# Super tiles of 8, 7 and 6 blocks, the sample's cache in free columns, and scores in one batch of four a block

**Profile.** How to read it: one execution, slowest core, us unless ns; L and a number is a source line. 1 busy time by engine, 2 the same in 40 slices (tenths; PEclk the granted TensorE clock), 3 DMA queues, 4 the chain that set the end, 5 groups by cost and what they waited for, 6 DMA issues and landing times.

```text
span 2975.0 us, 56153 instructions; the slowest of 8 cores (2961.8 to 2975.0 us)
## 1 busy us (share of the span) xinstructions
PE 2868.8 (96%) x18236; PEld 1566.3 (53%) x18236; DVE 1298.4 (44%) x2691; ACT 1154.7 (39%) x2198; POOL 1302.7 (44%) x1370
## 2 busy tenths in 40 slices
PE   7999999988899999999999999999999999999999
PEld 3566576654455555554555555455555555554554
DVE  4524535343353255245325523552464246325533
ACT  5325335342542263245225322532452254226321
POOL 3633535444273355337334542443364336334542
PEclk9999999999999999999999999999999999999999
DMA  9655666889955355434534645744444453535442
GB/s 180 115 100 95 111 109 115 151 145 176 168 102 103 65 93 116 89 68 100 108 72 86 128 92 122 149 95 83 82 82 99 81 103 69 103 72 97 84 91 65
DMA packets 72567, 309.53 MB, mean 104 GB/s; under 512 B 17120, under 2 KB 31456, under 8 KB 42976
## 3 DMA queue, kind: packets, MB, share of 16 engines
q0 software_dynamic: 45024, 263.34, 50.5%
q1 hardware_dynamic: 27264, 42.61, 4.8%
HBM read 557.96 MB, written 19.15 MB: 194 GB/s over the span
## 4 chain that ended last, share of the span: by engine, by line
PE 86%; DVE 3%; issue 3%; DMA 3%; ACT 2%; POOL 2%; DVEq 0%; ACTq 0%; SPq 0%; POOLq 0%
PE ps L865 51%; PE ps L1038 13%; PE ps L1051 8%; PE ps L1006 4%; PE ps L969 4%; PE ps L928 1%; DMA home<-biasall 1%; PE ps L959 1%; PE ps L904 1%; DMA ring<-wp 1%; DVE xnT L1213 1%; POOL bt L1463 1%; PE ps L879 1%; DVE tmp L1199 1%; PE ps L1017 1%
## 5 line engine op out<-in xcount | busy, mean ns | idle before, releaser
L865 PE MATMUL ps<-xnT,ring 128*128 128x384 bf16 (+5 forms) x9888 | 1884.0, 337 | 39.5 <-DVE MBR L1365 14.9
L865 PEld LDWEIGHTS ps<-xnT,ring 128*128 128x128 bf16 x9888 | 925.4, 98 | 815.7 <-issue 111.1
L1373 DVE SCALAR_TENSOR_TENSOR tmp<-tmp,ps 128x384 f32<-128x384 f32 (+3 forms) x552 | 321.2, 583 | 843.0 <-ACT tmp L1181 573.5
L1181 ACT ACTIVATE tmp<-ps,BGH 128x384 f32<-128x384 f32 (+3 forms) x552 | 333.6, 604 | 830.6 <-PE ps L865 817.8
L1521 POOL TENSOR_TENSOR tmp<-tmp 128x384 f32<-128x384 f32 (+3 forms) x184 | 193.0, 1049 | 526.6 <-DVE tmp L1373 526.5
L1463 POOL TENSOR_TENSOR bt<-PA,home 128x512 bf16<-128x512 f32 x296 | 368.5, 1270 | 98.8 <-ACT PA L1124 77.1
L1400 POOL DMA_DIRECT2D ring<-wp x240 | 136.5, 569 | 414.2 <-PE ps L893 223.0
L1521 POOL TENSOR_TENSOR MBR<-tmp 128x384 bf16<-128x384 f32 (+3 forms) x184 | 194.0, 1054 | 200.2 <-DVE tmp L1373 198.2
L1051 PE MATMUL ps<-MBR,ring 128*128 128x384 bf16 (+3 forms) x1472 | 263.1, 338 | 2.8 <-POOL MBR L1521 2.7
L1065 ACT ACTIVATE tmp<-ps 128x384 f32<-128x384 f32 (+3 forms) x200 | 99.4, 497 | 344.6 <-PE ps L865 341.2
L1051 PEld LDWEIGHTS ps<-MBR,ring 128*128 128x128 bf16 x1472 | 141.3, 98 | 117.8 <-issue 3.7
(11 more groups left out here) (112 smaller groups left out, 2412.9 us busy)
## 6 DMA issues: line engine op xcount, KB each, us to landing
ring<-wp POOLq DMA_DIRECT2D x132, 1024.0 KB, 8.9
ring<-wp POOLq DMA_DIRECT2D x96, 1152.0 KB, 9.2
ring<-wp POOLq DMA_DIRECT2D x12, 512.0 KB, 5.1
home<-xp SPq DMA_DIRECT2D x32, 192.0 KB, 9.8
yp<-tmp SPq DMA_DIRECT2D x32, 192.0 KB, 4.6
home<-xp SPq DMA_DIRECT2D x16, 256.0 KB, 12.0
home<-biasall SPq DMA_DIRECT2D x4, 1024.0 KB, 25.0
sko<-ck SPq DMA_DIRECT2D x4, 960.0 KB, 6.3
```

The costliest lines, as they stand in the source:

```text
L865: mm = pe.matmul(out, w[:, k, c0:c0 + nc_], xnT[:, k, cols], start=(k == 0), stop=(k == NCH - 1))
L1181: act.activation(TMPS[tg.index][:, 0:tl.n], PSB[psg.index][:, 0:tl.n], AF.Tanh, bias=BGH[:, bcol:bcol + 1], scale=0.5).then_inc(up("tgh", ...
L1373: dve.scalar_tensor_tensor(tg[:, 0:n], tg[:, 0:n], 1.0, PSB[it["psa"].index][:, 0:n], op0=ALU.add, op1=ALU.mult).then_inc(up("tg", key), 1)
```

**Starting point.**

| what | value |
|---|---|
| time, median of 3 | 2972.82 us |
| profiled execution, its own time | 2976.64 us |
| profiled execution, span of the slowest core | 2975.0 us |
| TensorE (PE) busy | 2868.8 us, 96% |
| VectorE (DVE), ScalarE (ACT), GpSimd (POOL) busy | 44%, 39%, 44% |
| DMA queue of the weights, share of 16 engines | 50.5% |
| granted TensorE clock, 8 cores | 0.993 to 0.995 |
| PE in the chain of waits that ended last | 86% |

**Reference program.**

```python
def reference(x_prompt, x_sample, cache_k, cache_v, state_conv, ...):
    for l in range(DEPTH):                       # 4 layers
        ...
        q, k, v, z_a, gate_b, conv_in, z_b, u, v_c, z_c, gates = _mixer_inputs(yp, p)
        y_a = _attn_prompt(q, k, v, sinks[l])    # window 128, 8 q heads on 2 kv heads
        conv_out, conv_last = _causal_conv(zeros, conv_in, conv_w[l])
        y_c = _spatial_gate(u, v_c, w_spatial[l], b_spatial[l])
        ...
        yp = _merge(yp, y_a, gate_b * conv_out, y_c, z_a, z_b, z_c, gates, p)
        q, k, v, z_a, gate_b, conv_in, z_b, u, v_c, z_c, gates = _mixer_inputs(ys, p)
        y_a, new_k, new_v = _attn_sample(q, k, v, cache_k[l], cache_v[l], sinks[l])
        ...                                      # same steps for the sample

def _mixer_inputs(x, p):
    xn = _rmsnorm(x, p["norm_w"])
    h = jnp.einsum("btd,de->bte", xn, p["w_in"]) # 1024 -> 7936 columns, split
    ...
def _sink_attend(q, k, v, dist, valid, sinks):
    ...
    e = jnp.exp(s - mx)
    prob = e / (e.sum(axis=-1, keepdims=True) + jnp.exp(sink - mx))
    return jnp.einsum("...kgqs,...skd->...qkgd", prob.astype(v.dtype), v)

def _merge(x, y_a, y_b, y_c, z_a, z_b, z_c, gates, p):
    a = jnp.einsum("bte,ed->btd", jax.nn.silu(z_a) * y_a, p["w_out_a"])
    b = jnp.einsum("bte,ed->btd", jax.nn.silu(z_b) * y_b, p["w_out_b"])
    c = jnp.einsum("bte,ed->btd", jax.nn.silu(z_c) * y_c, p["w_out_c"])
    m = gates[:, :, 0] * a + gates[:, :, 1] * b + gates[:, :, 2] * c
    return x + jnp.einsum("btd,de->bte", m, p["w_o"])
```

**Change tried.** The blocks are divided 8, 7 and 6 (with S) instead of 7, 7 and 7, and the shared buffers become 1024 columns wide. In layer 3 of the first super tile, where only the second tile is left, that tile is worked as two tiles of two blocks. The homes change sizes and roles. The sample's cached keys and values, which had two buffers of their own, go into the columns 768 to 1023 of xnT, PB and PC, which the last super tile doesn't use. In the last two super tiles, the four score matmuls of a block are one step, its scores and outputs take turns in four common banks, and its outputs come six and seven long steps later instead of three and four. The denominators over the sample's cache are one matmul of 256 columns instead of 16 of 16 columns. The four gate projections of S count as one long step.

```diff
 STS = [
-    [[0, 1, 2, 3], [4, 5, 6]],
-    [[7, 8, 9, 10], [11, 12, 13]],
-    [[14, 15, 16], [17, 18, 19, "S"]],
+    [[0, 1, 2, 3], [4, 5, 6, 7]],
+    [[8, 9, 10], [11, 12, 13, 14]],
+    [[15, 16, 17], [18, 19, "S"]],
 ]
-STW = 896
-HOME = [(0, 1, 2), (0, 2, 1), (1, 0, 2)]
-BIAS_AFTER = {(0, 1): (5,), (1, 1): (3, 7)}
+STW = 1024
+SPARE = 768
+HOME = [(0, 1, 2), (2, 0, 1), (1, 2, 0)]
+HOME_BLOCKS = (4, 4, 3)
+BIAS_AFTER = {(0, 2): (3,), (1, 1): (3, 7)}
+PARTS = {(0, 3): {1: [[4, 5], [6, 7]]}}
...
     psum_score = Ring(range(4, 6), banks)
     psum_att = Ring(range(6, 8), banks)
+    psum_block = Ring(range(4, 8), banks)
...
                 keep = [i for i, gb in enumerate(tl.blocks) if gb == "S" or gb >= least]
-                if keep:
-                    lst.append(Tile(tl.t, tl.c0 + 128 * keep[0], tl.blocks[keep[0]:]))
+                parts = PARTS.get((si, l), {}).get(tl.t, [tl.blocks[keep[0]:]] if keep else [])
+                for t, blocks in enumerate(parts, tl.t):
+                    lst.append(Tile(t, tl.c0 + 128 * tl.blocks.index(blocks[0]), blocks))
...
-                scored = [Item(h=h, **about) for h in range(2)]
+                scored = [Item(halves=halves, **about) for halves in (((0, 1),) if together else ((0,), (1,)))]
                 outs = [Item(kv=kv, **about) for kv in range(2)]
+                scores_in, outs_in = (psum_block, psum_block) if together else (psum_score, psum_att)
...
-                return [(scores(0), []), (scores(1), [out(0), out(1)])]
+                steps_of = [(scores(it), []) for it in scored]
+                steps_of[-1][1].extend([out(0), out(1)])
+                return steps_of
...
+            together = si > 0
...
                     for k, out in enumerate(atts[begun][1]):
-                        weave.after(3 + k, out)
+                        weave.after((6 if together else 3) + k, out)
...
-                            weave.long(step)
+                            weave.long(step, counts=c == 3)
...
-        HOMES = [sb("home0", [128, NCH, 512], F32), sb("home1", [128, NCH, 384], F32), sb("home2", [128, NCH, 512], F32)]
+        HOMES = [sb("home%d" % i, [128, NCH, 128 * n], F32) for i, n in enumerate(HOME_BLOCKS)]
...
-        CV = sb("CV", [128, NSEQ, 128], BF16)[:]
...
-        CKT = sb("CKT", [128, NSEQ, 128], BF16)
...
+        def cache_k(nn):
+            return xnT[:, nn // 2, SPARE + nn % 2 * 128:SPARE + nn % 2 * 128 + 128]
+
+        def cache_v(nn):
+            return (PB, PC)[nn // 8][:, nn % 4, SPARE + nn % 8 // 4 * 128:SPARE + nn % 8 // 4 * 128 + 128]
...
                         for par in range(2):
                             tp = dict(tile_position=(0, 64)) if par == 1 else {}
-                            for which in range(2):
-                                oap = pso[64 * par:64 * par + 64, 256 * which:256 * which + 256].rearrange("p (c q) -> p c q", c=2)
-                                pe.matmul(oap, Ve[:, slot + 1, kv, 0:64] if which == 0 else ONESB[:, 0:64], new[:, par::2, :],
-                                          start=True, stop=False, skip_group_check=True, **tp)
-                                for nn in range(NSEQ):
-                                    mm = pe.matmul(oap[:, :, nn * TS:(nn + 1) * TS], CV[:, nn, pr] if which == 0 else ONESB[:, 0:64],
-                                                   old[:, nn, par::2, :], start=False, stop=(nn == NSEQ - 1), skip_group_check=True, **tp)
+                            sums = pso[64 * par:64 * par + 64, 256:512]
+                            pe.matmul(sums.rearrange("p (c q) -> p c q", c=2), ONESB[:, 0:64], new[:, par::2, :],
+                                      start=True, stop=False, skip_group_check=True, **tp)
+                            pe.matmul(sums.rearrange("p (c n t) -> p n c t", c=2, t=TS), ONESB[:, 0:64], old[:, :, par::2, :],
+                                      start=False, stop=True, skip_group_check=True, **tp)
+                            oap = pso[64 * par:64 * par + 64, 0:256].rearrange("p (c q) -> p c q", c=2)
+                            pe.matmul(oap, Ve[:, slot + 1, kv, 0:64], new[:, par::2, :], start=True, stop=False, skip_group_check=True, **tp)
+                            for nn in range(NSEQ):
+                                mm = pe.matmul(oap[:, :, nn * TS:(nn + 1) * TS], cache_v(nn)[:, pr], old[:, nn, par::2, :],
+                                               start=False, stop=(nn == NSEQ - 1), skip_group_check=True, **tp)
...
                 elif what == "cache":
                     l = it["l"]
                     q.wait_ge(*free(it["ck"]))
-                    pool.dma_start(out=CKT[:], in_=ckt_d[l]).then_inc(up("ck", l, 16), 16)
+                    q.wait_ge(*at("ps", it["gates"]))
+                    pool.dma_start(out=xnT[:, :, SPARE:STW], in_=ckt_d[l].rearrange("p (k r) j -> p k (r j)", r=2)).then_inc(up("ck", l, 16), 16)
                     q.wait_ge(*free(it["cv"]))
-                    pool.dma_start(out=CV, in_=cv_d[l].rearrange("n j f -> j n f")).then_inc(up("cv", l, 16), 16)
+                    for n in range(0, NSEQ, 4):
+                        dst = (PB, PC)[n // 8][:, :, SPARE + n % 8 // 4 * 128:SPARE + n % 8 // 4 * 128 + 128]
+                        pool.dma_start(out=dst, in_=cv_d[l, n:n + 4].rearrange("c j f -> j c f")).then_inc(up("cv", l if n == NSEQ - 4 else (l, n), 16), 16)
```

More of the change, by code:

```diff
@@ L40, with behind @@
 STS = [
-    [[0, 1, 2, 3], [4, 5, 6]],
-    [[7, 8, 9, 10], [11, 12, 13]],
-    [[14, 15, 16], [17, 18, 19, "S"]],
-]
-STW = 896
-HOME = [(0, 1, 2), (0, 2, 1), (1, 0, 2)]
-BIAS_AFTER = {(0, 1): (5,), (1, 1): (3, 7)}
+    [[0, 1, 2, 3], [4, 5, 6, 7]],
+    [[8, 9, 10], [11, 12, 13, 14]],
+    [[15, 16, 17], [18, 19, "S"]],
+]
+STW = 1024
[4 more added lines that the diff above has]
+PARTS = {(0, 3): {1: [[4, 5], [6, 7]]}}
 GROUPS = [(0, 1, 2, 3), (4, 5), (6,), (7,)]
 def home(si, t):
-    return HOME[si][t]
+    return HOME[si][min(t, 1)]
+def behind(si, l, t):
+    return 1 if (si, l) in PARTS and t == 2 else t
 class Slot:
@@ L143, in after, with long @@
         self.later.append((self.i + lag, len(self.later), step, tag))
-    def long(self, step):
+    def long(self, step, counts=True):
         step()
+        if not counts:
+            return
         self.i += 1
@@ L303, in order_of_work @@
                 it["cv"] = cv_slot = cvs.take()
+                it["gates"] = now["gates"]
                 do("cache", it)
@@ L375, in att_steps, with scores @@
                 about = dict(si=si, l=l, tl=tl, bi=bi, gb=gb, bc=bc, slot=bc // 128, first=si == 0 and gb == first_out)
-                scored = [Item(h=h, **about) for h in range(2)]
+                scored = [Item(halves=halves, **about) for halves in (((0, 1),) if together else ((0,), (1,)))]
                 outs = [Item(kv=kv, **about) for kv in range(2)]
-                def scores(h):
+                scores_in, outs_in = (psum_block, psum_block) if together else (psum_score, psum_att)
+                def scores(it):
                     def step():
-                        it = scored[h]
-                        for kv in range(2):
[L383 to L388, removed]
+                        for h in it["halves"]:
+                            for kv in range(2):
+                                x = "%d%d" % (kv, h)
+                                it["sc" + x] = scores_in.take()
+                                it["sc" + x].until = ("ex", (si, l, gb, kv, h))
+                        for kv in range(2):
+                            for h in it["halves"]:
+                                x = "%d%d" % (kv, h)
+                                it["ex" + x] = exs.take()
+                                it["ex" + x].until = ("pt", (si, l, gb, kv, h))
+                                it["pt" + x] = bts.take()
+                                outs[kv]["pt%d" % h] = it["pt" + x]
                         do("att_scores", it)
@@ L394, in step @@
                         it = outs[kv]
-                        it["pso"] = now["att"] = psum_att.take()
+                        it["pso"] = now["att"] = outs_in.take()
                         it["pso"].until = ("ya", (si, l, gb, kv))
@@ L627, in order_of_work @@
                     for tn in tiles_at(si, l + 1)[0]:
-                        if tn.t == tl.t:
+                        if behind(si, l + 1, tn.t) == tl.t:
                             follow(si, l + 1, tn, lambda c: c + 1, lambda i: GROUPS[i][-1] + (5 if i == 0 else 4 if i == 1 else 3), NCH + 2, NCH + 3)
@@ L798, in name_of @@
             return names[key] if key in names else key
+        def cache_k(nn):
+            return xnT[:, nn // 2, SPARE + nn % 2 * 128:SPARE + nn % 2 * 128 + 128]
+        def cache_v(nn):
+            return (PB, PC)[nn // 8][:, nn % 4, SPARE + nn % 8 // 4 * 128:SPARE + nn % 8 // 4 * 128 + 128]
         def x_of(si, tl, c):
-            c0 = tl.c0 - tiles_of(si)[tl.t].c0
+            c0 = tl.c0 - tiles_of(si)[min(tl.t, 1)].c0
```

(41 more changed lines are left out.)

**Predicted.** TensorE was taken as the bound, busy for 2868.8 of 2975.0 us. The terms +15 - 6 - 15 - 4 - 5 + 2 summed to -13 us, giving 2960 us, between 2943 and 2978.

**Outcome.** About level: a run takes 0.5% more time than it did.

The changed kernel takes 2987.97 us (median of 4 runs, 2983.07 to 2992.59) against 2973.02 us before (4 runs): the ratio is 1.005, with a 95% interval of 1.0038 to 1.0062, so it is slower by about 15 us. The forecast was 2960 us, faster. The profiled execution spans 2985.3 us on the slowest core.

What follows compares the result with a forecast made beforehand.

Steps and rivals of the forecast that it cites:

- batches of four scores with a lag of six: Last two super tiles: batching should take about 5 us of score and output waits away, an estimate.
- the 7.9 and 2.2 us: Waits read from the profile to estimate the batch's 5 us; 7.9 is first scores behind the turn awaiting exponentials.
- the 15 us of idle time at the turn: Layer 3 of the first super tile and the turn behind it: some 15 us of TensorE idle time should return.
- The sentence on the other side: Strongest way to slower: gaps stay, sharing four banks makes scores wait for outputs; about 2984 us; slower by over 0.2%: 0.16.
- its time of 2984 us: Time if the gaps stay: 15 - 6 + 2 leaves about 2984 us.
- one 512-wide pass traded for two 256-wide ones: All layers, one more tile of 584 matmuls: 584 x (0.259 - 0.234), about 15 us added.
- the denominators, 6 us: 256 denominator matmuls of 16 columns, 10.4 us, become 16 more of 256, about 4.4 us: minus 6 us.
- two tiles, a fourth block per weight load and an earlier bias load: First super tile's layer 3 and the turn: some 15 us of idle time returned, 4 us by the clock.
- the 2 us forecast for the start: Start of the kernel: a wider second tile costs perhaps 2 us.
- the missing gain of 19 us: Layer 3 of the first super tile and the turn: 15 us of idle time and 4 us by the clock.

**Why the prediction was wrong.**

**The outcome and its main cause.** The kernel became slower by 15 us because the batch of four scores, in the last super tile, makes the scores wait for banks: 15.1 us of such waits stand there, and none without the batch. With the batch taken out and all else kept, the kernel took 2967.8 us, 0.24% less than the kernel before, and the last super tile 950.2 us instead of 971.8. With the batch alone on the old division it was no slower (ratio 0.9992). So it is neither part but their meeting. Which feature of the new last super tile makes the difference is in part argued. Its six blocks in two tiles of three give long steps of 1.3 us only (eight matmuls of 384 columns in 1.46 us, of which the last's tail overlaps with what follows: (1.46 - 0.326) / 7 = 0.162 us each), where the old one had steps of 1.3 and 1.7 us, while GpSimd's four products of a batch take 4.9 us in one run as before. Beginning the batches every four long steps instead of every four or five, as on the old division, gave back 7.8 us of the 21.6, mostly by the clock; narrower or wider tiles alone weren't tried. How the delay travels is seen in the trace. GpSimd begins its products late, since the product ahead of them waits for VectorE, and three buffers for four exponentials pass this on: the fourth exponential holds ScalarE, the convolution's copy behind it holds VectorE, VectorE's division behind that holds the bank, and PE stands 2.3 us and then runs for 3.4 us at half the clock, two to four times in the last super tile, by core. A fourth buffer alone took 14.4 us of the 21.6 away.

**The step that failed: that batches of four scores with a lag of six would save about 5 us of waits.** In the changed kernel the batch cost 21.6 us in the last super tile and left the second as it was (1076.0 us with it, 1077.0 without). It brought 20.9 us of waits of the scores on the output product, and there was hardly anything to save: without the batch, the outputs of the last two super tiles wait 0.9 us for GpSimd's products on the new division. On the old division the batch did shorten the second and third super tiles, by 5.6 and 4.3 us, but not by waits: 7.7 us of waits of outputs on products went, 10.1 us of waits of scores came, PE's idle time stayed, and its busy time fell by 4.0 and 4.4 us. The prediction also took its price from the wrong places: of the 7.9 and 2.2 us that it read, 1.6 and the 2.2 us lie in the first super tile, where no batch is made, and the 7.9 us were already part of the 15 us of idle time at the turn. And it took the saving as independent of the tile widths and of the number of exponential buffers, which the code has at three. The sentence on the other side named sharing four banks as a danger, without a price; its mechanism is what happened, though the banks only passed the delay on: with four exponential buffers on the same four banks the waits of the scores in the last super tile fell from 15.1 to 0.5 us. That its time of 2984 us is near the measured 2988 is luck, since it holds 15 us for the narrower tiles, which should cost about 1, and nothing for the waits.

**Mis-sized: that one 512-wide pass traded for two 256-wide ones costs 15 us.** It should cost about 1 us, worked out from the distances between starts; no run has this trade alone. The prediction divided a form's busy time by its count, and that holds the tail of each chain of eight, in which the next chain already runs. Back to back, the timeline of the kernel before has 29 matmuls of 512 columns in 6.42 us:

```profile
1299.76 6.42 PE L1051 MATMUL ps<-MBR,ring 128*128 128x512 bf16 x29
```

Less one full duration of 0.379 us that is 0.216 us each. In the changed kernel eight of 256 columns take 1.05 us:

```profile
802.66 1.05 PE L889 MATMUL ps<-xnT,ring 128*128 128x256 bf16 x8
```

Less 0.274 us and over seven that is 0.111 us, and 0.109 is the median from start to start. So 584 x (2 x 0.109 - 0.216) is 1.2 us. The Trainium skill, "TensorE: Matmul & The Clock Gate", section "Back-to-back issue gap", gives N / 2.4 + 2.5 ns for an isolated matmul, 215.8 ns for 512 columns, and about 131 ns for 512 columns in a stream of weight loads and matmuls. The trace shows 0.216 us in such a stream, so it bears out the first figure and not the second.

**Right: the denominators, 6 us.** Timeline rows of one half of an output of the sample, before and after:

```profile
2224.24 0.30 PE L949 MATMUL ps<-bt,Ve 128*64 128x256 bf16 x1
2224.37 0.65 PE L952 MATMUL ps<-bt,CV 128*64 128x16 bf16 x16
2224.87 0.28 PE L949 MATMUL ps<-bt,ONESB 128*64 128x256 bf16 x1
2224.99 0.55 PE L952 MATMUL ps<-bt,ONESB 128*64 128x16 bf16 x13
```

```profile
2336.49 0.30 PE L974 MATMUL ps<-bt,ONESB 128*64 128x256 bf16 x1
2336.63 0.27 PE L976 MATMUL ps<-bt,ONESB 128*64 128x256 bf16 x1
2336.74 0.27 PE L979 MATMUL ps<-bt,Ve 128*64 128x256 bf16 x1
2336.84 0.39 PE L981 MATMUL ps<-bt,PB 128*64 128x16 bf16 x8
```

The small denominator matmuls lie (0.55 - 0.176) / 12 = 0.031 us apart, so 16 take 0.5 us; the one that stands for them (line 976) takes 0.11 us until the next starts. Over the eight sample outputs of the span, the stretches of all their matmuls went from 19.7 to 13.3 us (medians of the cores), minus 6.4 us.

**Wrong: that two tiles, a fourth block per weight load and an earlier bias load return 15 us of idle time and 4 us by the clock.** Without the batch, the division and the denominators together were worth 5.9 us by the times, and the denominators alone are 6.4, so the division gave nothing that can be measured. The gains are there one by one: layer 3 of the first super tile grew by 34.3 us, where a block of a layer is worth 268.1 / 7 = 38.3 us in the second super tile; the first layer behind the turn is 4.6 us shorter, its wait for exponentials 3.6 us instead of 6.3; and the last super tile fell by 167.1 us, some 7 more than four blocks and the denominators account for. They were given back nearby: layer 2 of the first super tile grew by 45.0 us, 6.7 more than a block, with a wait of 3.2 us for a product of GpSimd and, on the slowest core, three stretches at half the clock, near 548, 565 and 592 us; its layer 0 grew by 41.2 us, 2.9 above a block, about the 2 us forecast for the start; and the last layer of the second super tile is 3.9 us longer. Removing gaps in the layer with one tile was taken for a saving of the whole, while other gaps opened a layer earlier; what stalls there wasn't tried apart. The mis-sized 15 us of cost and the missing gain of 19 us nearly cancelled: all of the sum but the batch was -8 us, and all of the kernel but the batch measured -5.9 us. That they are close is luck, by two errors of opposite sign.

**What to carry to other kernels.**

Before work is batched on one engine, count the buffers behind it: a batch larger than its ring of buffers can turn the last member into a wait, and on engines with a fixed order that wait reaches everything queued behind, up to the engine that bounds the kernel. Here one more buffer took 14.4 us of 21.6 away. Look at the shortest steps that the batch will meet, not at their mean; here the same batch was harmless in steps of 1.3 and 1.7 us mixed and cost some 21 us where all steps take 1.3 us, though the width of the steps wasn't tried alone. Price a matmul by the distance from start to start in a long chain, never by a group's busy time over its count.

**What the runs showed of the hardware.**

A VectorE copy of 128x32 fp32 values from SBUF to SBUF took 0.18 us at its shortest and 4.54 us while GpSimd ran four products of 1.23 us back to back: it ended 0.04 us after the last of them. It thus waited through several GpSimd instructions, not one. In the kernel with four exponential buffers such copies took 3.9 us or longer three times, each ending 0.04 us after the last of the four products, and they held the convolution behind them; the kernel before had one copy of 4.71 us, of 128x2 values, that ended likewise. The Trainium skill, "SBUF — State Buffer", section "SBUF: two separate sides", calls the ports that VectorE and GpSimd share an exclusive lock held for a whole instruction; the trace agrees in that the copy ends with GpSimd's work, and shows it standing for nearly four instructions.

Behind a gap of 2.3 us on PE, in a stretch that was busy ahead of it, the granted clock fell to the 1.2 GHz level: sixteen matmuls of 384 columns took 4.46 us there where 2.76 us is usual. In the kernel without the batch no such gap stands in layers 1 to 3 of the last super tile, and the clock was not lowered there. With the batches begun every four long steps the longest such wait was 1.7 us, and there the clock was not lowered either.
